# Triangular inverses of a gated delta rule by 32x32 diagonal blocks and block joins, in a two-block transformer kernel

## The diff under test

The 128x128 inverse is split. `extract` packs the 32x32 diagonal blocks of L of 16 matrices into one tile of 128x512: block i of matrix n on partitions 32i to 32i+31, columns 32n to 32n+31 (`Tc`, and the transposes in `TTc`). Small products with the identity do the packing, and DVE makes the seeds of them with two operations; GpSimd's `seeds` go. Four levels (1 to 4) run on the packed tiles, each product as 64 products of 32x32x32 per half (16 matrices x 4 blocks). `join32` computes the off-diagonal blocks between neighbouring 32-blocks, `join64` those between the 64-blocks, with products of 32x32 and 64x64; ScalarE places the diagonal blocks in `TTm`. Multiplying by beta is split between DVE and ScalarE. GpSimd zeroes `TTm` and `T64`. The fills stay on DVE, in another order.

```diff
-        DELTA = [("prepare", 0)]
-        for lv in range(1, 7):
-            DELTA += [("level", 0, lv), ("fill", lv - 1)]
-        DELTA += [("prepare", 1)]
-        for lv in range(1, 7):
-            DELTA += [("level", 1, lv), ("fill", 5 + lv)]
-            if lv in (2, 4):
-                DELTA += [("advance", lv // 2 - 1)]
-        DELTA += [("fill", 12), ("fill", 13), ("advance", 2), ("fill", 14), ("fill", 15), ("advance", 3), ("fill", 16)]
+        DELTA = [("prepare", 0), ("fill", 0), ("extract", 0)]
+        for lv in range(1, 5):
+            DELTA += [("level", 0, lv), ("fill", lv)]
+        DELTA += [("join32", 0), ("fill", 5), ("join64", 0), ("fill", 6), ("prepare", 1), ("advance", 0), ("fill", 7), ("extract", 1)]
+        for lv in range(1, 5):
+            DELTA += [("level", 1, lv), ("fill", 7 + lv)]
+            if lv == 2:
+                DELTA += [("advance", 1)]
+        DELTA += [("join32", 1), ("fill", 12), ("join64", 1), ("fill", 13), ("advance", 2), ("fill", 14), ("fill", 15), ("advance", 3), ("fill", 16)]
...
         # TensorE
+            def extract(half):
...
+                for name, straight in (("xT", True), ("xTT", False)):
+                    bank = A.take(pe, (name, half))
+                    for n in range(16):
+                        for i in range(4):
+                            block = dec[BK(i), n // 4, (n % 4) * P + BLK * i:(n % 4) * P + BLK * i + BLK]
+                            eye = ident[BK(i), BK(i)]
+                            ins = mm(bank[BK(i), BK(n)], eye if straight else block, block if straight else eye, start=True, stop=True)
+                    A.done((name, half), ins)
             def level(half, lv):
...
+                bank = A.take(pe, ("m1", half, lv))
+                for n in range(16):
+                    for i in range(4):
+                        a = (n % 4) * P + BLK * i
+                        ins = mm(bank[BK(i), BK(n)], LTm[BK(i), n // 4, a:a + BLK], Tc[BK(i), n, :], start=True, stop=True)
+                A.done(("m1", half, lv), ins)
...
+                for name, straight in (("dt", True), ("dtt", False)):
+                    bank = A.take(pe, (name, half, lv))
+                    for n in range(16):
+                        for i in range(4):
+                            l, r = (TTc, Mc) if straight else (Mc, TTc)
+                            ins = mm(bank[BK(i), BK(n)], l[BK(i), n, :], r[BK(i), n, :], start=True, stop=True)
+                    A.done((name, half, lv), ins)
+            def join32(half):
...
+                # m5: 32 products of 32x32x32, d5: 16, dt5: 32
...
+            def join64(half):
...
+                # m6: 16 products of 64x64x64, dt6: 16
...
         # DVE
+            def extract(half):
+                for name, dst in (("xT", Tc), ("xTT", TTc)):
+                    n = (name, half)
+                    ins = V.tensor_tensor(dst, blks(A.full(dve, n)[:, :]), over(c_one("pairs", BLK), 16), ALU.mult)
+                    A.free(n, ins)
+                    A.moved(dve, n)
+                    V.tensor_tensor(dst, dst, over(c_one("eye", BLK), 16), ALU.add).then_inc(seed_ready, 1)
             def level(half, lv):
...
+                A.free(n, V.tensor_tensor(Mc, blks(A.full(dve, n)[:, :]), over(mask, 16), ALU.mult))
...
+                for name, dst in (("dt", Tc), ("dtt", TTc)):
+                    n = (name, half, lv)
+                    A.free(n, V.tensor_tensor(dst, dst, blks(A.full(dve, n)[:, :]), ALU.subtract))
...
         # GpSimd
-            seeds(0)
+            G.memset(TTm[:, :, :], 0.0).then_inc(tt_zeroed, 1)
             keys(0)
-            seeds(1)
+            zero64(0)
+            keys(1)
```

More of the change, by code:

```diff
@@ L39 @@
 NARROW = 128
-C_ALL = dict(ident=0, ones=128, ustrict=256, iota=384)
-C_ALL_W = 640
+BLK = 32
+C_ALL = dict(ident=0, ones=128, ustrict=256, iota=384, pick=640)
+C_ALL_W = 641
 C_ONE = dict(ones64=0, rot64=128, sel=256, u_fwd=512, u_bwd=640, strict_fwd=768, strict_bwd=896,
-             incl_fwd=1024, incl_bwd=1152, level=1280, cos=2176, sin=2432)
-C_ONE_W = 2688
+             incl_fwd=1024, incl_bwd=1152, pairs=1280, eye=1440, cos=1472, sin=1728)
+C_ONE_W = 1984
 C_TWO = dict(rot128=0, cos=128, sin=384, ret=640, causal=2176)
@@ L71, in shape_constants @@
     allc[:, 384:640] = np.arange(256)[None, :]
+    allc[:, 640] = i % 32 == 0
     def rotation(hd):
@@ L94, in shape_constants @@
     one[:, c["incl_bwd"]:c["incl_bwd"] + P] = np.where(row >= col, 0, NEG)
-    for lv in range(7):
+    r32, c32 = i[:, None] % BLK, np.arange(BLK)[None, :]
+    for lv in range(5):
         s = 1 << lv
-        pair = (row // (2 * s) == col // (2 * s)) & (row // s != col // s)
-        one[:, c["level"] + lv * P:c["level"] + (lv + 1) * P] = pair * (-1.0 if lv == 0 else 1.0)
+        pair = (r32 // (2 * s) == c32 // (2 * s)) & (r32 // s != c32 // s)
+        one[:, c["pairs"] + lv * BLK:c["pairs"] + (lv + 1) * BLK] = pair * (-1.0 if lv == 0 else 1.0)
+    one[:, c["eye"]:c["eye"] + BLK] = r32 == c32
     t = np.arange(T)
@@ L195, in build @@
         con = sb("con", [P, C_ALL_W])
-        con2 = sb("con2", [P, C_ONE_W])
+        con2 = sb("con2", [P, max(C_ONE_W, C_TWO_W)])
         vec = sb("vec", [P, 4, P])
@@ L285, in build @@
         TTm = at(G0 + 0, 8, 512)
-        Tm = at(G0 + 4096, 4, 512)
+        Tc = at(G0 + 4096, 16, BLK)
+        TTc = at(G0 + 4608, 16, BLK)
+        Mc = at(G0 + 5120, 16, BLK)
+        M64 = at(G0 + 4096, 2, 512)
         LTm = at(G0 + 6144, 4, 512)
         dec = at(G0 + 8192, 4, 512)
+        T64 = arena[:, G0 + 8192:G0 + 9216].rearrange("p (s d h w) -> p s d h w", s=2, d=2, h=4)
         kbe = at(G0 + 10240, 2, 512)
@@ L355, in build @@
             sem("ttb_ready"), sem("qdec_ready"))
+        diag_final, diag_placed, tt_zeroed, t64_zeroed = sem("diag_final"), sem("diag_placed"), sem("tt_zeroed"), sem("t64_zeroed")
+        joined32, joined64, m64_ready, beta_half = sem("joined32"), sem("joined64"), sem("m64_ready"), sem("beta_half")
         hn_sq, hn_out = sem("hn_sq"), sem("hn_out")
@@ L507, in build @@
         GROUPS = [[(s, d) for s in (2 * half, 2 * half + 1) for d in range(2)] for half in range(2)]
-        DELTA = [("prepare", 0)]
-        for lv in range(1, 7):
-            DELTA += [("level", 0, lv), ("fill", lv - 1)]
-        DELTA += [("prepare", 1)]
-        for lv in range(1, 7):
-            DELTA += [("level", 1, lv), ("fill", 5 + lv)]
-            if lv in (2, 4):
-                DELTA += [("advance", lv // 2 - 1)]
-        DELTA += [("fill", 12), ("fill", 13), ("advance", 2), ("fill", 14), ("fill", 15), ("advance", 3), ("fill", 16)]
+        DELTA = [("prepare", 0), ("fill", 0), ("extract", 0)]
[7 more added lines that the diff above has]
+        DELTA += [("join32", 1), ("fill", 12), ("join64", 1), ("fill", 13), ("advance", 2), ("fill", 14), ("fill", 15), ("advance", 3), ("fill", 16)]
+        blocks = lambda ap: ap.rearrange("p (s d h) w -> p s d h w", s=2, d=2)
+        BK = lambda i: slice(BLK * i, BLK * i + BLK)
+        PAIRS = [[(0, 1), (2, 3)], [(1, 0), (3, 2)]]
+        INNER = [(0, 1), (3, 2)]
+        HALF = [slice(0, 64), slice(64, 128)]
         SLOTS2 = [("qr", 6, i) for i in range(4)] + [("kr", 8, i) for i in range(4)] + \
@@ L828, in prepare @@
                     A.done(("lt", g), ins)
-            def level(half, lv):
[L832 to L838, removed]
-                    for h in range(4):
[L840 to L854, removed]
-                    for h in range(4):
-                        c = slice(h * P, (h + 1) * P)
-                        ins = mm(bank[:, c], dec[:, g % 4, c], TTm[:, g, c], start=True, stop=True)
-                    A.done(("dtt", g, lv), ins)
@@ new lines, in level @@
+            def level(half, lv):
+                if lv == 1:
+                    for s, d in GROUPS[half]:
+                        A.moved(pe, ("lt", 2 * s + d))
+                    pe.wait_ge(seed_ready, 2 * half + 1)
+                else:
+                    A.moved(pe, ("dt", half, lv - 1))
+                bank = A.take(pe, ("m1", half, lv))
[4 more added lines that the diff above has]
+                A.done(("m1", half, lv), ins)
+                if lv == 1:
+                    pe.wait_ge(seed_ready, 2 * half + 2)
+                else:
+                    A.moved(pe, ("dtt", half, lv - 1))
+                A.moved(pe, ("m1", half, lv))
+                for name, straight in (("dt", True), ("dtt", False)):
[5 more added lines that the diff above has]
+                    A.done((name, half, lv), ins)
@@ new lines, in join32 @@
+            def join32(half):
+                A.moved(pe, ("dt", half, 4))
+                bank = A.take(pe, ("m5", half))
+                for s in range(2):
+                    for h in range(4):
+                        for p in range(2):
+                            for d in range(2):
+                                a, b = PAIRS[d][p]
+                                n = (2 * s + d) * 4 + h
```

(145 more changed lines are left out.)

## The program it belongs to

```
L[i, j] = beta[i] * exp(g[i] - g[j]) * (K K^T)[i, j]     for j before i, else 0
T       = (I + L)^-1                                     128 x 128, unit triangular
out     : T, times beta, is applied to the values and to the decayed keys;
          a state of 128 x 128 per head and direction goes from chunk to chunk
```

## The kernel as it stood

| | before |
|---|---|
| median of three runs | 2377.49 us (2367.68 to 2383.53) |
| profiled execution, its own time | 2387.64 us |
| span of the profile | 2385.8 us |
| TensorE matmul busy | 2214.7 us (93%), 11028 matmuls |
| TensorE weight loads busy | 1858.9 us (78%), 11028 loads |
| DVE busy | 1329.6 us (56%) |
| ScalarE busy | 893.5 us (37%) |
| GpSimd busy | 83.8 us (4%) |
| chain that ended last | TensorE 87%, DVE 7%, ScalarE 3%, GpSimd 2% |

### Its profile

The page is one execution under the profiler, slowest core; times in us unless marked ns, Lnnn a source line. Parts: engine busy times, 40 slices in busy tenths (PEclk is TensorE's granted clock), DMA queues, the critical chain, the costliest instruction groups (busy, mean ns, idle before and its releaser), DMA issues.

```text
span 2385.8 us, 28237 instructions
## 1 busy us (share of the span) xinstructions
PE 2214.7 (93%) x11028; PEld 1858.9 (78%) x11028; DVE 1329.6 (56%) x2256; ACT 893.5 (37%) x1307; POOL 83.8 (4%) x104
## 2 busy tenths in 40 slices
PE   7899777879999999899999998899998999999998
PEld 4646777878888887688888867687877888788887
DVE  0422267772554511423334031798987989798896
ACT  2323402001111022210001121686766768686774
POOL 0000041330000000000000000000000000000000
PEclk8999688888999979899998998799999999999998
DMA  9311001134877733137766302498988989898993
GB/s 302 120 53 56 16 18 54 56 104 151 275 247 239 255 106 124 53 124 251 242 235 224 124 1 97 136 384 292 368 301 320 331 313 364 280 376 305 355 333 124
DMA packets 313714, 483.63 MB, mean 203 GB/s; under 512 B 14461, under 2 KB 202318, under 8 KB 313294
## 3 DMA queue, kind: packets, MB, share of 16 engines
q1 hardware_dynamic: 309920, 478.52, 58.1%
q10 hardware_dynamic: 3630, 2.90, 0.4%
HBM read 480.33 MB, written 1.05 MB: 202 GB/s over the span
## 4 chain that ended last, share of the span: by engine, by line
PE 87%; DVE 7%; ACT 3%; POOL 2%; issue 1%; DMA 0%; SPq 0%; DVEq 0%; ACTq 0%
PE bank L606 14%; PE bank L943 13%; PE bank L1116 10%; PE bank L1118 10%; PE bank L1117 10%; PE bank L964 6%; PE bank L1009 2%; PE bank L585 2%; PE bank L852 2%; DVE facc L1784 2%; PE bank L857 2%; PE bank L654 1%; PE bank L550 1%; PE bank L1138 1%; PE bank L672 1%
## 5 line engine op out<-in xcount | busy, mean ns | idle before, releaser
L2190 DVE TENSOR_TENSOR ring_parts<-ring,ring_parts 128x1024 fp32r<-128x1024 f32 x480 | 583.3, 1225 | 98.5 <-ACT ring_parts L1640 62.4
L1640 ACT ACTIVATE ring_parts<-ring 128x1024 fp32r<-128x1024 f32 x480 | 509.4, 1063 | 189.1 <-PE bank L1118 188.5
L606 PE MATMUL bank<-arena,ring 128*128 128x256 f32 (+1 forms) x1360 | 345.8, 413 | 7.0 <-ACT arena L1356 3.3
L606 PEld LDWEIGHTS bank<-arena,ring 128*128 128x128 f32 x1360 | 262.4, 195 | 79.4 <-issue 42.7
L1116 PE MATMUL bank<-ring_parts,xg_parts 128*128 128x512 f32 (+1 forms) x768 | 297.9, 388 | 23.8 <-issue 10.7
L943 PE MATMUL bank<-arena,ring 128*128 128x256 f32 x1408 | 316.7, 384 | 2.4 <-ACT arena L1356 2.4
L943 PEld LDWEIGHTS bank<-arena,ring 128*128 128x128 f32 x1408 | 268.5, 192 | 39.1 <-issue 2.8
L1117 PE MATMUL bank<-ring_parts,xg_parts 128*128 128x512 f32 (+1 forms) x768 | 290.2, 378 | 3.9 <-issue 3.9
L1118 PE MATMUL bank<-ring_parts,xg_parts 128*128 128x512 f32 (+1 forms) x768 | 290.2, 378 | 0.0
L1116 PEld LDWEIGHTS bank<-ring_parts,xg_parts 128*128 128x128 f32 x768 | 147.7, 192 | 51.6 <-issue 24.0
L1118 PEld LDWEIGHTS bank<-ring_parts,xg_parts 128*128 128x128 f32 x768 | 147.7, 192 | 31.0 <-issue 4.1
(11 more groups left out here) (310 smaller groups left out, 2632.9 us busy)
## 6 DMA issues: line engine op xcount, KB each, us to landing
ring<-in_moe_w_up_dram SPq DMA_DIRECT2D x176, 512.0 KB, 5.7
ring<-in_moe_w_gate_dram SPq DMA_DIRECT2D x152, 512.0 KB, 5.4
ring<-in_moe_w_down_dram SPq DMA_DIRECT2D x152, 512.0 KB, 5.4
ring<-in_ada_w_dram SPq DMA_DIRECT2D x48, 1024.0 KB, 5.3
ring<-in_w_in_dram SPq DMA_DIRECT2D x39, 1024.0 KB, 5.8
ring<-in_w_mod_dram SPq DMA_DIRECT2D x24, 1024.0 KB, 5.3
ring<-in_w_up_dram SPq DMA_DIRECT2D x22, 1024.0 KB, 5.1
ring<-in_w_out_dram SPq DMA_DIRECT2D x12, 1024.0 KB, 5.1
```

Source lines behind the costliest of these rows:

```text
L606: ins = mm(bank[:, 0:width], w[:, k, j * P:(j + 1) * P], h[:, k, 0:width], start=k == 0, stop=k == KT - 1)
L1640: F(wH[n % AHEAD], raw[n % HALVES], ACT.Copy).then_inc(wh_ready, 1)
L2190: V.tensor_tensor(wL[n % AHEAD], raw[n % HALVES], wH[n % AHEAD], ALU.subtract).then_inc(wl_ready, 1)
```

## Expected

TensorE, paced by weight loads, takes turns with DVE. Seeds and levels, 38 + 133 = 171 us, become 129 us of pairs plus 16, 20 and 6: 171 us, no gain; fills give -8 us: 2370 us, range 2335 to 2450.

## Timing with the edit

The edit saved 1.0% of the run time.

| | before | changed |
|---|---|---|
| median of the comparison | 2380.51 us (2367.68 to 2383.91, 4 runs) | 2354.33 us (2343.62 to 2357.62, 4 runs) |
| ratio to before, 95% interval | | 0.9897 (0.9867 to 0.9926) |
| profiled execution, its own time | 2387.64 us | 2357.62 us |

The change takes 1.0% off, about 26 us. The page of the changed kernel: busy us, share of the span, number of instructions; then the instruction queue with packets and MB.

What follows compares the result with a forecast made beforehand.

Steps and rivals of the forecast that it cites:

- The small blocks give no gain: Seeds and levels: about 171 us before, and 171 us with packed small products, joins and extraction.
- The seeds hold TensorE for 19 us a half, 38 us in all: Head of each half: sixteen GpSimd seed operations keep TensorE standing for 19 us; removing them takes off 38 us.
- A pair of 32 columns takes 32 ns, a quarter of the load of 128 columns: Small products: weight load sets the pair's cost, a quarter is 28 ns, taken as 32; 4,032 pairs make 129 us.
- rival of 22 ns a pair and 2330 us: Small products: if neighbouring row groups overlap, a pair takes 22 ns and the kernel 2330 us; no chance of its own.
- About 2 us of mask and waits per level: Small levels: about 2 us of mask and waits each on the path besides the pairs, 16 us in all.
- Extraction costs 256 pairs at 32 ns and 3 us, 11 us a half: Packing the diagonal blocks: its pairs at 32 ns each, plus 3 us per extraction on the path, 6 us for both.
- One fill fewer in front of the advance gives 3.5 us, a few more elsewhere: Behind the last level: one fill fewer gives about 3.5 us; fills no longer holding masks, a few more: -8 us.
- What follows passes the difference on whole: The program behind the changed stage is bound by TensorE and passes on the stage's whole time difference.
- A lower granted clock as the way to slower: Small products: would act like a 55 ns floor per pair, which adds 93 us, 2463 us; no chance of its own.

## Looking back

### Why the prediction was right, and where its sum was off

**The main cause.** The 26 us come from two parts of the change that need no small block: the seeds leave GpSimd, and the fills stand earlier. With the old 128x128 levels and the seeds moved to DVE alone the kernel took 2366.1 us, with the fills alone in the early order 2366.4 us, about 10 us each below the kernel before; with both 2353.3 us, and the changed kernel beside it on the same chip 2356.5 us (0.9892 and 0.9895 of before). The 32x32 blocks brought nothing to the total; they made the stage 11 us shorter in the profiles of these two runs, and the rest of the program was 15 us longer there.

**The forecast** was 2370 us, 2335 to 2450 us, with nearly equal chances for faster by over 1%, within 1% and slower by over 1%. The measured 2354 us lie inside this wide range, and 2370 us lay on the faster side; it forecast a gain of 8 us, and the gain was 26 us. That it came as near as it did is in part luck: the stage gained 30 us more than the sum had, and the rest of the program gave some of it back.

- *The small blocks give no gain.* Right for the total. In the first half four small levels and two joins took 66.1 us, six large levels 67.6 us. The two joins alone took 16.3 us there, where the sum had 224 pairs at 32 ns and 10 us, 17.2 us.
- *The seeds hold TensorE for 19 us a half, 38 us in all.* Too large. TensorE's waits for them were 24.7 us in both halves, and with DVE making them, 8.2 us of waits were left and the kernel gained 10.6 us.
- *A pair of 32 columns takes 32 ns, a quarter of the load of 128 columns.* The number came close by luck, the reason was wrong. A pair goes every 15 ns, and after 128 pairs, 256 instructions, TensorE stands for some 1.5 to 1.8 us. Streaming twice the columns left the time as it was or a little shorter (2346.9 us); issuing each product twice cost 83.9 us for 3,072 pairs, 27 ns each. What is paid is instructions, not columns. The forecast's rival of 22 ns a pair and 2330 us, by overlapping row groups, had the overlap right; the supply kept the mean at 27 to 29 ns. The Trainium skill, "Runtime: NRT & Kernel Launch", section "Instruction fetch mechanics", says that an engine's instructions are refilled in blocks of 16 KiB, 256 instructions, and that the cost of crossing from one block to the next is mostly hidden. The trace agrees with the block (24 packets for 6,144 instructions) and shows the cost unhidden once a block is used up in 1.9 us.
- *About 2 us of mask and waits per level come on top of the pairs.* This term was mis-sized. DVE's mask and subtractions run while TensorE would stand for instructions anyway: from burst to burst it is 3.38 us with a mask between (307.59 to 310.97 us) and 3.46 us without. A level took 12.4 us, where the sum had 384 x 32 ns + 2 us = 14.3 us. Eight levels at that pace make 15 us of the 30 us by which the stage gained more than forecast.
- *Extraction costs 256 pairs at 32 ns and 3 us, 11 us a half.* It cost less, 5.0 us in the first half (from 300.9 to 305.9 us). From the start of the stage to the first level product the first half fell from 29.8 to 17.7 us, 12 us where the sum left 8.
- *One fill fewer in front of the advance gives 3.5 us, a few more elsewhere.* Too small. Two fills went from that place, and TensorE's two waits for fills there had been 7.1 and 2.4 us; the order of the fills alone was worth 10 us with the old levels.
- *What follows passes the difference on whole.* This step missed. The stage, from the first product of the first prepare to the first product of the norm behind it, got 38 us shorter (260.3 to 222.5 us by the traces), the median time 26 us, the two profiled executions 30 us. The rest of the program, with the same instructions, took 1838.5 us before and 1844.8 and 1841.4 us in two profiles of the changed kernel, and 1826.1 and 1830.9 us in two of the large products with both parts. The difference lies in the pace of the same matmuls: TensorE was idle for 82 to 87 us of the rest in every profile, at granted clocks of 0.95 and 0.96. That the small blocks cause the longer rest is not shown: it took 1832 and 1834 us behind the two kernels with widened and with doubled small products, and 1822 to 1838 us behind the five profiles with large ones, so the ranges meet. Why the stage's 11 us do not show in the total is open: no run isolates it.
- *A lower granted clock as the way to slower.* The clock did fall. In the first half it was 1.00 during the extraction, up to 306 us, and TensorE was busy for 1.6 of the last 4 us before that. In the four small levels and the joins it was 0.50 (half of full speed, the 1.2 GHz level), with TensorE busy for 36 of 66 us, against 0.97 in the large levels. It did not cost the stage much: with products of twice the columns the clock was 0.81 on the mean of the stage instead of 0.65, and the stage took 220.1 us instead of 222.5 us.

How products can go every 15 ns when the trace gives each 0.24 us (the median at 0.50): the four blocks of a matrix lie on four groups of 32 partitions, and so in four different 32x32 tiles of the array. The Trainium skill, "TensorE: Matmul & The Clock Gate", section "Part 3: Packing small matmuls — row/col tiling", says that matmuls addressed to different 32x32 tiles run concurrently in the array. The trace agrees: 128 matmuls of 0.24 us each pass in 1.93 us.

### What to carry to other kernels

Cutting a product into blocks saves arithmetic and multiplies instructions; count the instructions. In this kernel a long run of 32x32 pairs of fp32 weight load and matmul cost 27 to 30 ns a pair, though the pair itself took 15 ns and twice the columns cost nothing more. When a change moves several things, run the small ones alone: moving the seeds to another engine and a few lines of order gave the same time as the rewritten algorithm. A stage that got shorter by 38 us in a trace was not 38 us of the total here; read the rest of the program in the same windows.

### What the runs showed of the hardware that was not expected

- With these small pairs TensorE drains 256 instructions in 1.9 us and then waits for more: it was 3.46 and 3.74 us from burst to burst. The longest of the eight stands at the first product of a level, 3.4 us, came while 1 MB of weights was being transferred; that the transfer caused it is not shown.
- The length of a burst follows the granted clock and the columns (1.93 us for 32 columns at 0.50, 3.31 us for 118 pairs of 64 columns at 0.50, 1.93 us for 127 of them at 1.00), the distance of the bursts hardly does: 3.46 us from start to start at 0.50 with 32 columns, 3.66 us from a burst of 64 columns at 1.00 to the next.
- The 8,302 matmuls behind the stage are the same in every kernel, and that stretch took 1822 to 1845 us in the nine profiles of this case, a spread of twice what either part of this change was worth. TensorE's idle time in it was 82 to 87 us throughout: what varied is how long the same matmuls took.
